# One trunk layer on one core: a shorter routing chain with the source rows planned first, and 5 MB of loads issued behind the first token gather

**Trace summary.** One profiled execution on the slowest core, in us unless ns is written; L12 is line 12 of the kernel. 1 busy time (PEld: TensorE's weight loads), 2 busy tenths in 40 slices (PEclk: granted clock), 3 DMA queues, 4 the chain that ended last, 5 costly groups with the idle time before them and its releaser, 6 DMA issues.

```text
span 977.4 us, 13114 instructions
## 1 busy us (share of the span) xinstructions
PE 898.3 (92%) x4571; PEld 616.4 (63%) x4571; DVE 477.0 (49%) x1162; ACT 359.0 (37%) x840; POOL 203.1 (21%) x305
## 2 busy tenths in 40 slices
PE   8999999999999899999879999989997777778998
PEld 8987878787887666645556778863332222223786
DVE  3573473737465589838787646541111112115552
ACT  4533443424243488843346523201111112114321
POOL 1241320404040144485600010010111011100100
PEclk9999999999999999999999999899999999999999
DMA  7434242332221511101412277889999999993511
GB/s 214 141 113 136 65 135 84 116 87 64 86 66 44 186 36 32 31 2 66 162 33 75 51 248 290 289 313 371 418 417 419 418 418 417 417 416 161 194 47 51
DMA packets 80086, 179.10 MB, mean 183 GB/s; under 512 B 16850, under 2 KB 32260, under 8 KB 80020
## 3 DMA queue, kind: packets, MB, share of 16 engines
q1 hardware_dynamic: 71556, 160.27, 45.3%
q0 software_dynamic: 7424, 17.98, 5.0%
q10 hardware_dynamic: 1040, 0.00, 0.1%
HBM read 163.92 MB, written 21.64 MB: 190 GB/s over the span
## 4 chain that ended last, share of the span: by engine, by line
PE 35%; DMA 15%; DVE 4%; issue 1%; ACT 1%; SPq 0%; DVEq 0%; ACTq 0%; POOLq 0%
DMA raw_e<-in_w_ei 12%; PE acc L677 6%; PE acc L805 5%; PE acc L1400 4%; PE acc L1437 4%; PE acc L693 3%; PE acc L1550 2%; PE tp L1383 2%; DMA raw_e<-in_w_eo 2%; PE acc L775 1%; PE acc L1511 1%; PE acc L1613 1%; PE tp L1534 1%; PE tp L666 1%; DMA xg<-hn_rows,src_row 1%
## 5 line engine op out<-in xcount | busy, mean ns | idle before, releaser
L1400 PE MATMUL acc<-whi,lhi 128*128 128x512 f32 (+2 forms) x432 | 168.8, 391 | 3.6 <-DVE wlo L1872 3.5
L1400 PE MATMUL acc<-whi,llo 128*128 128x512 f32 (+2 forms) x432 | 165.8, 384 | 0.0
L1400 PE MATMUL acc<-wlo,lhi 128*128 128x512 f32 (+2 forms) x432 | 165.8, 384 | 0.0
L677 PE MATMUL acc<-raw_e,xT 128*64 128x512 f32 x500 | 119.0, 605 | 29.3 <-DMA raw_e<-in_w_ei 27.8
L677 PEld LDWEIGHTS acc<-raw_e,xT 128*64 128x64 f32 x500 | 36.5, 138 | 107.5 <-issue 105.6
L1656 ACT ACTIVATE whi<-raw,gcol 128x512 fp32r<-128x512 f32 (+2 forms) x96 | 61.7, 690 | 114.8 <-issue 113.1
L1400 PEld LDWEIGHTS acc<-whi,lhi 128*128 128x128 f32 x432 | 81.3, 188 | 21.7 <-DVE wlo L1872 5.8
L1400 PEld LDWEIGHTS acc<-whi,llo 128*128 128x128 f32 x432 | 81.2, 188 | 16.7
L1400 PEld LDWEIGHTS acc<-wlo,lhi 128*128 128x128 f32 x432 | 81.4, 188 | 15.5
L1872 DVE SCALAR_TENSOR_TENSOR wlo<-raw,gcol,whi 128x512 fp32r<-128x512 f32 (+2 forms) x96 | 64.8, 717 | 47.3 <-ACT whi L1656 47.2
L1083 DVE TENSOR_TENSOR gg<-acc,gg 128x256 f32<-128x256 f32 x16 | 6.8, 425 | 133.8 <-ACT gg L828 133.8
(11 more groups left out here) (269 smaller groups left out, 1510.6 us busy)
## 6 DMA issues: line engine op xcount, KB each, us to landing
raw_e<-in_w_ei SPq DMA_DIRECT2D x125, 512.0 KB, 16.0
raw_e<-in_w_eo SPq DMA_DIRECT2D x64, 512.0 KB, 16.4
raw<-in_w_in SPq DMA_DIRECT2D x40, 512.0 KB, 3.5
raw<-in_w_out SPq DMA_DIRECT2D x8, 512.0 KB, 5.9
wp_raw<-in_w_ple_gate SPq DMA_DIRECT2D x8, 512.0 KB, 12.7
raw_e<-y_rows SPq DMA_DIRECT2D x4, 1024.0 KB, 8.6
va_rows<-raw POOLq DMA_DIRECT2D x12, 256.0 KB, 3.1
vh<-va_rows SPq DMA_DIRECT2D x8, 384.0 KB, 3.5
```

The source lines that it names most:

```text
L677: mm = pe.matmul(acc[rows, 0, :], xT[:, 2 * c + k, rows], tile_in(slots[2 * c + b])[:, 512 * k:512 * k + 512], start=(c == 0 and k == 0), ...
L1400: mm = pe.matmul(bank, x, W[w], start=(kk == 0 and x is hi and w == 0), stop=(kk == c.kt - 1 and x is lo))
```

**Starting point.**

- Time of the kernel before, median of 3 runs: 979.54 us (977.26 to 979.7)
- The profiled execution's own time: 979.22 us
- Its span: 977.4 us
- PE busy: 898.3 us (92%)
- DVE busy: 477.0 us (49%)
- ACT busy: 359.0 us (37%)
- POOL busy: 203.1 us (21%)
- Moved by DMA: 179.10 MB, mean 183 GB/s
- Chain that ended last, by engine: PE 35%, DMA 15%, DVE 4%
- Its largest single share: DMA raw_e<-in_w_ei 12%

**Computes.**

```python
hn = _rms(h, w['g_ffn']).reshape(b * s, D_MODEL)
h = h + _hier_moe(hn, ...)
h = h + jax.nn.sigmoid(_rms(h, w['g_ple']) @ w['w_ple_gate']) * (pe @ w['w_ple_proj'])

def _hier_moe(x, w_rg, b_rg, w_re, b_re, w_ei, w_eo):
    n = x.shape[0]
    p_grp = softmax(x @ w_rg + b_rg)
    p_top, g_sel = lax.top_k(p_grp, 1)                      # one of 4 groups
    le = (x @ w_re + b_re).reshape(n, N_GROUPS, EXP_PER_GROUP)
    le = jnp.take_along_axis(le, g_sel[:, :, None], axis=1)[:, 0]
    v_top, i_top = lax.top_k(le, 2)                         # two of its 8 experts
    w_top = softmax(v_top) * p_top
    e_id = g_sel * EXP_PER_GROUP + i_top
    gate = jnp.sum(one_hot(e_id, 32) * w_top[..., None], axis=1)
    for e in range(32):
        a, b = jnp.split(x @ w_ei[e], 2, axis=-1)           # 1024 -> 2 x 256
        y = y + gate[:, e:e + 1] * ((silu(a) * b) @ w_eo[e])  # 256 -> 1024
    return y
```

**Modification.** The arithmetic from the ranks to the source rows is rewritten with fewer operations: one scan gives the block starts, one operation replaces a compare and a multiply, two pairs of operations become one each, and empty rows are marked by an offset instead of a compare, a sum and a subtraction. The plan product is split: ten matmuls of 25 columns for the source rows alone, then ten of 50 columns for the destination rows and gates. The gate arithmetic, the block list and the expert list move behind the operands of the first product, and `routed` becomes two steps: after the first, GpSimd issues the first gather; after the second, the others start. The last normalised rows are written after the last logits instead of before. On SyncE's queue two of the eight rows of gate weights stay ahead of the last store; the other six, `w_ple_proj`, p and weight tile 27 wait for the second step and for the first gather to land, and stand ahead of tile 28. The second gather waits for the first. The matmuls without use become 13 and 2 instead of 18 and 16. A table of permuted places (`slot_at`) is written over the mask before the routing, but in the lines of the diff no operation reads it; the plan compares with `io128` as before.

```diff
             for n in range(SLOTS_E, PRELOADED - 1):
                 fixed_tile(sp, n)
+            for k in range(3, 5):
+                gate_weights(k)
             store_rows(TILES - 1)
-            for k in range(3, 7):
+            sp.wait_ge(routed, 2)
+            sp.wait_ge(ld_xg[0], 16)
+            fixed_tile(sp, PRELOADED - 1)
+            for t in range(TILES):
+                sp.dma_start(ptok(t)[0:ROWS[t], :], a["p"][t * P:t * P + ROWS[t], :]).then_inc(ld_p, 16)
+            for k in (5, 6, 7, 0, 1, 2):
                 gate_weights(k)
-            gate_weights(7)
-            sp.wait_ge(logits_done, TILES)
-            for k in range(2):
-                gate_weights(k)
-            sp.wait_ge(hn_sent, 16 * TILES)
-            gate_weights(2)
             sp.dma_start(wj_raw[:, :, :], a["w_ple_proj"].rearrange("(k p) n -> p k n", p=P)).then_inc(ld_wj, 16)
             sp.dma_start(gcol_ple, a["g_ple"].rearrange("(k p) -> p k", p=P),
                          allow_slow_non_contiguous=True).then_inc(ld_wp, 16)
-            sp.wait_ge(routed, 1)
-            fixed_tile(sp, PRELOADED - 1)
-            for t in range(TILES):
-                sp.dma_start(ptok(t)[0:ROWS[t], :], a["p"][t * P:t * P + ROWS[t], :]).then_inc(ld_p, 16)
...
-            keep_busy(18, 1)
+            keep_busy(13, 1)
             for n in range(2 * TILES):
                 if n % TILES == 0:
                     pe.wait_ge(plan_in, n // TILES + 1)
-                mm = pe.matmul(acc[:, 0, 0:3 * PAIRS], R["in_block"][:, n, :], R["what"][:, n, :], start=(n == 0),
+                mm = pe.matmul(acc[:, 0, 0:PAIRS], R["in_block"][:, n, :], R["what"][:, n, 0:PAIRS], start=(n == 0),
                                stop=(n == 2 * TILES - 1))
             mm.then_inc(plan_done, 1)
-            keep_busy(16, 1)
-            pe.wait_ge(routed, 1)
+            pe.wait_ge(plan_in, 3)
+            for n in range(2 * TILES):
+                mm = pe.matmul(acc[:, 2, 0:2 * PAIRS], R["in_block"][:, n, :], R["what"][:, n, PAIRS:3 * PAIRS],
+                               start=(n == 0), stop=(n == 2 * TILES - 1))
+            mm.then_inc(plan_done, 1)
+            keep_busy(ROUTE_FILL, 1)
+            pe.wait_ge(routed, 2)
...
-        R["in_block"] = big[:, 0:2 * TILES * P].rearrange("p (a b) -> p a b", b=P)
-        R["ge"] = big[:, 2 * TILES * P:2 * TILES * (P + PAIRS + 1)].rearrange("p (a b) -> p a b", b=PAIRS + 1)
+        R["in_block"] = rt[:, 2560:2560 + 2 * TILES * P].rearrange("p (a b) -> p a b", b=P)
+        R["ge"] = big[:, D:D + 2 * TILES * (PAIRS + 1)].rearrange("p (a b) -> p a b", b=PAIRS + 1)
...
         def late_vector(dve, link):
             io128, io_pair, io_slots, io_e = (iota[:, 0:P], iota[:, P:P + PAIRS + 1], iota[:, 160:160 + MORE + 1],
                                               iota[:, 192:192 + NE])
+            dve.wait_ge(rank_done, 1)
+            ranks = acc[:, 5, 0:(TILES + 1) * NE].rearrange("p (t e) -> p t e", e=NE)
+            cnt = R["cnt"]
+            link(dve.tensor_tensor(R["more"], ranks[:, TILES, :].unsqueeze(2).broadcast_to([P, NE, MORE]),
+                                   io_slots[:, 1:].unsqueeze(1).broadcast_to([P, NE, MORE]), ALU.is_gt))
+            link(dve.tensor_reduce(cnt[:, 1:NE + 1], R["more"], AX.X, ALU.add))
+            link(dve.tensor_tensor_scan(R["startof"], R["step"], cnt[:, 0:NE], float(NE), ALU.add, ALU.add))
+            link(dve.scalar_tensor_tensor(R["later"], ranks[:, 0:TILES, :], float(SLOTS),
+                                          R["startof"].unsqueeze(1).broadcast_to([P, TILES, NE]), ALU.is_ge, ALU.mult))
+            link(dve.tensor_tensor(R["later"], R["later"], io_e.unsqueeze(1).broadcast_to([P, TILES, NE]), ALU.add))
+            link(dve.scalar_tensor_tensor(R["slotbase"], R["later"], float(SLOTS), ranks[:, 0:TILES, :], ALU.mult,
+                                          ALU.add))
+            for j in range(2):
+                ins = dve.tensor_tensor(R["hot1"][:, j, :, :], R["hot1"][:, j, :, :], R["slotbase"], ALU.mult)
+            link(ins)
+            link(dve.tensor_reduce(R["slot"], R["hot1"].rearrange("p j t e -> p (j t) e"), AX.X, ALU.add))
+            both = R["slot"].rearrange("p (j t) -> p j t", j=2)
+            link(dve.tensor_tensor(both, both, token[:, :, 2].unsqueeze(1).broadcast_to([P, 2, TILES]), ALU.add))
+            n2 = 2 * TILES
+            link(dve.tensor_tensor(R["ge"], io_pair.unsqueeze(1).broadcast_to([P, n2, PAIRS + 1]),
+                                   R["slot"].unsqueeze(2).broadcast_to([P, n2, PAIRS + 1]), ALU.is_le))
+            dve.tensor_tensor(R["oh_blk"], R["ge"][:, :, 0:PAIRS], R["ge"][:, :, 1:PAIRS + 1], ALU.subtract)
+            link(dve.tensor_reduce(R["nge"], R["ge"][:, :, 1:PAIRS + 1], AX.X, ALU.add))
+            link(dve.scalar_tensor_tensor(R["slot"], R["nge"], -float(P), R["slot"], ALU.mult, ALU.add))
+            for j in range(2):
+                part_ = slice(j * TILES, j * TILES + TILES)
+                dve.tensor_tensor(R["in_block"][:, part_, :], R["slot"][:, part_].unsqueeze(2).broadcast_to([P, TILES, P]),
+                                  io128.unsqueeze(1).broadcast_to([P, TILES, P]), ALU.is_equal)
+                dve.tensor_tensor(R["what"][:, part_, 0:PAIRS], R["oh_blk"][:, part_, :],
+                                  token[:, :, 0:1].broadcast_to([P, TILES, PAIRS]), ALU.mult).then_inc(plan_in, 1)
             dve.wait_ge(grp_exp, 1)
             link(dve.tensor_reduce(R["gsum"], R["e_grp"], AX.X, ALU.add))
             link(dve.reciprocal(R["gsum"], R["gsum"]))
@@ -998,78 +1035,39 @@
             link(dve.tensor_scalar(R["d2"], R["e2"], 1.0, None, ALU.add))
             link(dve.reciprocal(R["d2"], R["d2"]))
             link(dve.tensor_tensor(R["w"][:, 0, :], R["d2"], R["gsum"], ALU.mult))
-            dve.tensor_tensor(R["w"][:, 1, :], R["w"][:, 0, :], R["e2"], ALU.mult)
-            dve.wait_ge(rank_done, 1)
-            ranks = acc[:, 5, 0:(TILES + 1) * NE].rearrange("p (t e) -> p t e", e=NE)
-            dve.tensor_scalar(R["later"], ranks[:, 0:TILES, :], float(SLOTS), None, ALU.is_ge)
-            link(dve.tensor_tensor(R["more"], ranks[:, TILES, :].unsqueeze(2).broadcast_to([P, NE, MORE]),
-                                   io_slots[:, 1:].unsqueeze(1).broadcast_to([P, NE, MORE]), ALU.is_gt))
-            link(dve.tensor_reduce(R["cnt"], R["more"], AX.X, ALU.add))
-            link(dve.tensor_tensor_scan(R["cum"], ones[:, 0:NE], R["cnt"], 0.0, ALU.mult, ALU.add))
-            link(dve.tensor_tensor(R["startof"], R["cum"], R["cnt"], ALU.subtract))
-            link(dve.tensor_scalar(R["startof"], R["startof"], float(NE - 1), None, ALU.add))
-            link(dve.tensor_tensor(R["startof"], R["startof"], io_e, ALU.subtract))
-            link(dve.tensor_tensor(R["later"], R["later"], R["startof"].unsqueeze(1).broadcast_to([P, TILES, NE]),
-                                   ALU.mult))
-            link(dve.tensor_tensor(R["later"], R["later"], io_e.unsqueeze(1).broadcast_to([P, TILES, NE]), ALU.add))
-            link(dve.scalar_tensor_tensor(R["slotbase"], R["later"], float(SLOTS), ranks[:, 0:TILES, :], ALU.mult,
-                                          ALU.add))
-            for j in range(2):
-                ins = dve.tensor_tensor(R["hot1"][:, j, :, :], R["hot1"][:, j, :, :], R["slotbase"], ALU.mult)
-            link(ins)
-            for j in range(2):
-                ins = dve.tensor_reduce(R["slot"][:, j * TILES:j * TILES + TILES], R["hot1"][:, j, :, :], AX.X,
-                                        ALU.add)
-            link(ins)
-            for j in range(2):
-                ins = dve.tensor_tensor(R["slot"][:, j * TILES:j * TILES + TILES],
-                                        R["slot"][:, j * TILES:j * TILES + TILES], token[:, :, 2], ALU.add)
-            link(ins)
-            n2 = 2 * TILES
-            link(dve.tensor_tensor(R["ge"], io_pair.unsqueeze(1).broadcast_to([P, n2, PAIRS + 1]),
-                                   R["slot"].unsqueeze(2).broadcast_to([P, n2, PAIRS + 1]), ALU.is_le))
-            dve.tensor_tensor(R["oh_blk"], R["ge"][:, :, 0:PAIRS], R["ge"][:, :, 1:PAIRS + 1], ALU.subtract)
-            link(dve.tensor_reduce(R["nge"], R["ge"], AX.X, ALU.add))
-            link(dve.scalar_tensor_tensor(R["slot"], R["nge"], -float(P), R["slot"], ALU.mult, ALU.add))
-            link(dve.tensor_scalar(R["slot"], R["slot"], float(P), None, ALU.add))
+            link(dve.tensor_tensor(R["w"][:, 1, :], R["w"][:, 0, :], R["e2"], ALU.mult))
+            dve.wait_ge(plan_done, 1)
+            dve.tensor_scalar(src_row[:, 0:PAIRS], acc[:, 0, 0:PAIRS], EMPTY, None, ALU.add).then_inc(routed, 1)
+            dve.wait_ge(plan_in, 2)
             for j in range(2):
                 part_ = slice(j * TILES, j * TILES + TILES)
-                dve.tensor_tensor(R["in_block"][:, part_, :], R["slot"][:, part_].unsqueeze(2).broadcast_to([P, TILES, P]),
```

(52 more changed lines are left out.)

**Effect.** New time over old: 1.0042, so close to no change.

Over 14 executions each, the kernel after takes 983.31 us (979.52 to 986.63) and the kernel before 978.16 us (974.74 to 981.74): a ratio of 1.0042, with a 95% interval of 1.0025 to 1.0058. The change makes the kernel slower by some 4 to 5 us; by the medians it is 5.2. The executions of one kernel spread by 7 us, and with them the mean granted clock of TensorE (after: 979.5 to 980.3 us in the five at 0.995, 982.3 to 986.6 us in the nine at 0.982 to 0.993), so medians of many executions are compared, and traces with an eye on the clock.

A forecast was written before the change was run, and what follows sets the result against it. Expert-weight transfers end the phase, so only unused transfer time before them counts. TensorE's 7 us earlier start is given back by a new 8 to 9 us hole, as large as the old: net gain 0 to 1, 978.5 us, range 974.5 to 982.5.

The forecast's parts named there:

- The transfers set the end, not TensorE.: From 700 to 880 us expert weights move at 417 GB/s and end the phase; TensorE idles 35 of 180 us.
- The source rows come out 4 us earlier.: Routing arithmetic before the first gather: source rows out near 642.2 us instead of 646.2.
- On empty queues the gather takes 3 us instead of 6.7.: First gather of tokens: about 3 us with queues empty, not 6.7; TensorE starts the experts about 7 us earlier.
- The queues drain near 639 us and refill near 647.5; the new empty stretch is 8 to 9 us, as large as the old.: Transfer queues around the first gather: drain near 639 instead of 653.5 us; new hole 8 to 9 us, old 8.7.
- The loads wait for the gather.: Sync engine's queue: loads moved behind the first gather issue only once it has landed, refilling the queue near 647.5 us.
- The way to the faster side: a gather of 2 us and rows before 641.: First gather on empty queues: hole shrinks to 5 us, kernel about 975 us; faster by over 0.3% given 0.32.

**Why the prediction was wrong.**

The forecast was 978.5 us, almost no change, in a range of 974.5 to 982.5; measured were 983.31 us. The kernel became slower because the loads that used to fill the transfer queues while the plan was made were put behind it and behind the first gather, and the queues stood empty longer. The number that shows it: with the new order of the loads alone, chain and fills as before, the kernel took 984.85 us against 978.33 us of the kernel before, timed in turn with it (ratio 1.0073, 1.0047 to 1.0100); with the new routing chain alone and the loads in their old order it took 977.35 us (0.9986, 0.9963 to 1.0009).

- *The transfers set the end, not TensorE.* Right. TensorE began the experts at 648.9 us, 7.1 us earlier than in the profile that the prediction read, as forecast, and 4.7 us earlier than in an execution of the kernel before with the clock at 1.0 (653.6 us), and had its first long wait for a weight tile at 687 us instead of 733. When the fills were lengthened until it started only after 658 us, the median stayed at 983.27 us. Over 13 traces the span less the unused transfer time between 600 and 680 us is 953.2 to 955.4 us.
- *The source rows come out 4 us earlier.* Right: the first gather was started by GpSimd at 640.63 us, against 644.91 us in that execution of the kernel before. The chain from the ranks to the gather took 9.8 us in place of 13.3; the rest is that the ranks came 0.8 us earlier.
- *On empty queues the gather takes 3 us instead of 6.7.* Too low. With empty queues it took 4.38 us, measured with the loads alone moved; with full ones 6.5 to 8.5 us. So clearing the way is worth 2 to 4 us of TensorE's start.
- *The queues drain near 639 us and refill near 647.5; the new empty stretch is 8 to 9 us, as large as the old.* This is the step that failed, and both sides of the comparison were mis-sized.
  - The new stretch lacks 11.2 us from 635 to 670 us (windows at 190, 67, 202, 326, 412, 379 and 409 GB/s in place of 417). The empty part came out much as forecast: the queues ran dry near 637, the loads were let go at 645.6, and up to 645 us 6.9 us were lost. What the sum left without a size is the refill: from 645 to 655 us, with p's rows and the second gather in front, the transfers moved only 202 and 326 GB/s and lost 3.7 us more. With the gate rows in front, in the run that released them by the first step of the plan, the same two windows moved 405 and 415.
  - The old stretch was 8.7 us in the profile that the prediction read, but in that execution TensorE's clock had fallen to 0.53 and 0.79 between 625 and 635 us and the plan came 2.3 us late. In an execution with the clock at 1.0 the same count gives 5.7 us.
  - Over one fixed stretch, the 80 us from 600 to 680, the kernel after left 24.6 us unused and that execution of the kernel before 19.8: 4.8 us more, and its span was longer by 4.7 (978.2 against 973.5 us). The first profile of the kernel before left 23.4 us unused, and its span of 977.4 us is only 0.8 short of the kernel after's, nearly as forecast. That is chance: it was an execution from the slower half of its kernel's, and the one profiled of the kernel after was among its fastest.
- *The loads wait for the gather.* Right to within 0.7 us: SyncE waited 14.2 us, until the first gather landed near 644.9, and 0.7 us more for the second step of the plan, which came only after the second plan product (4.51 us on TensorE in a window with a granted clock of 0.55, so mostly at 1.2 of its 2.4 GHz). Releasing the six gate rows and the projection by the first step alone, with no wait for the landing, brought the kernel back to 977.68 us (ratio 1.0004, 0.9986 to 1.0022): the wait costs, not the place in the queue.
- *The way to the faster side: a gather of 2 us and rows before 641.* The rows were there before 641 us, but in the kernel after the gather took 4.2 us and not 2, so this was not put to the test. Even after 2 us the second step of the plan would have held the loads until 645.6 us, so no load would have moved earlier (an estimate from the same trace).

That the shorter chain gains once the queues are not left empty is shown by two runs. With the loads in their old order and fills in five of TensorE's gaps it took 975.00 us (ratio 0.9953, 0.9938 to 0.9968), while fills in two of these gaps of the kernel before left it at 978.00 (0.9993, 0.9971 to 1.0016). With the loads split by time, three gate rows and the projection ahead, so that the queues are still moving when the gather starts, and the rest let go with the second step of the plan and without the wait for the gather, it took 974.21 us (0.9973, 0.9957 to 0.9989), and with the fills 972.78 us (0.9951, 0.9932 to 0.9969). With the old chain the same split took 982.40 us (1.0030, 1.0011 to 1.0050), so the split by itself gains nothing; that it has to be tuned to the moment at which the plan is ready fits this, but was not tested.

**What to carry to other kernels.**

Where a later phase is bound by transfers, count the unused transfer time before it, over one fixed stretch, in GB/s against the full rate, and count the slow refill behind the empty part too: here it followed the end more closely than TensorE's start did. Loads that depend on nothing belong into the wait for a plan; take only as many out of the way of a small urgent gather as keep the queues busy until it starts, and let the rest go by the earliest event that makes them safe. Read the granted clock of the stretch before taking one trace as the base of a sum.

**What the runs showed of the hardware.**

A gather of some 0.3 MB (0.97 MB in three, in the kernel after) needed 4.38 us from its start on GpSimd with the queues empty, and 6.5 to 8.5 us with SyncE's transfers in flight, so full queues beside it slowed it by less than a factor of two. Nor did it wait for all that was issued ahead of it: with the loads in their old order behind the new chain it started at 640.44 us and let its reader go 7.72 us later, at 648.2, while the projection, which SyncE had issued at 636.32 us, landed 13.3 us after that, at 649.6. The Trainium skill, "DMA: Bandwidth & Descriptors", section "Queues, rings and completion order", says that each transfer engine takes turns between the queues that have work, packet by packet. The traces agree with that.

TensorE's clock fell in stretches in which it was mostly busy: 0.53 in 625 to 630 us of the first profile of the kernel before with 5.00 of 5 us busy in the rows, and 1.00 in the same window of another execution of the same code with 3.73 us busy. The rows of the window in which the clock is low thus don't show what lowered it; the slower clock itself lengthens the busy time. Filling two gaps ahead of that window left the median where it was (978.00 us); filling the gaps of the kernel with the new chain and the old loads took it from 977.35 to 975.00 us. From 500 to 550 us, in code that all these kernels share, the granted clock was 1.00 in eight of 13 traces and 0.94 to 0.98 in the other five, and those five reached a group of matmuls near 606 us 0.4 to 3.5 us later than the eight.
